# Identity multiplies on TensorE in three waits of each layer of a hybrid encoder

## The edit

At each of the three places TensorE takes a bank of its own from the list, multiplies the 128x128 float32 identity with itself into it 22, 20 or 40 times, and sets the bank free itself. Nobody reads the result. The list of jobs has six more entries, so that later jobs stand in other banks than before.

```diff
@@ schedule
         s.add(("cols", l))
+        s.add(("spin", l, "first"))
         s.add(*[("hT", l, 0, t, q) for t in range(NT) for q in range(2)])
...
+        s.add(("spin", l, "merge"))
         s.add(*[("mT", l, t, q) for t in range(NT) for q in range(2)])
...
+        s.add(("spin", l, "norm"))
         s.add(*[("hT", l, 1, t, q) for t in range(NT) for q in range(2)])
@@ constants
+SPINS = {"first": 22, "merge": 20, "norm": 40}
@@ TensorE's program
+            def spin(l, where):
+
+                n = SPINS[where]
+                o = begin(("spin", l, where))
+                for i in range(n):
+                    ins = mm(o[:, i % 4 * P:(i % 4 + 1) * P], ident[:], ident[:], True, True)
+                    if i == n - 2:
+                        ins.then_inc(S(f"bank_free{WHERE[('spin', l, where)][0]}"), 1)
+                end(ins)
...
+                spin(l, "first")
                 make_hT(0)
...
+                spin(l, "merge")
                 pe.wait_ge(S("merged_ready"), (l + 1) * 12)
...
                     token_group([("wo", l, hf, t) for t in range(NT)], mT)
+                spin(l, "norm")
                 make_hT(1)
```

## The computation

```python
# x (1, 256, 1024) float32, two layers
for layer in range(2):
    mod = silu(c) @ w_ada[layer] + b_ada[layer]
    sh1, sc1, gt1, sh2, sc2, gt2 = split(mod, 6)
    h = rms(x, g_mix[layer]) * (1 + sc1) + sh1
    # input projection, then three mixers (gated DeltaNet, mLSTM, GLA), and
    # merged = sum over g of sigmoid(h @ w_mg[g] + b_mg[g]) * (y[g] @ w_br[g])
    x = x + gt1 * (merged @ w_o[layer])
    h = rms(x, g_ffn[layer]) * (1 + sc2) + sh2
    # layer 0: SwiGLU of width 2816; layer 1: 8 SwiGLU experts of width 3584, the two best of each token
    x = x + gt2 * ffn(h)
out = rms(x, g_final)
```

## Where the time went without the edit

| | |
|---|---|
| median of 3 runs | 2201.82 us (2198.02 to 2204.18) |
| profiled execution | 2199.47 us, span 2197.7 us |
| mean granted clock | 0.948 |
| PE busy | 1972.2 us (90%) |
| DVE busy | 1395.7 us (64%) |
| ACT busy | 1136.6 us (52%) |
| chain that ended last | PE 79%, DVE 12% |
| PE idle before hT of the first norm | 6.14 us (layer 0), 6.12 us (layer 1) |
| PE idle before mT | 5.37 us, 5.01 us |
| PE idle before hT of the second norm | 10.85 us, 9.63 us |

### Its profile

How to read it: one execution, slowest core, us unless ns; L and a number is a source line. 1 busy time by engine, 2 the same in 40 slices (tenths; PEclk the granted TensorE clock), 3 DMA queues, 4 the chain that set the end, 5 groups by cost and what they waited for, 6 DMA issues and landing times.

```text
span 2197.7 us, 25597 instructions
## 1 busy us (share of the span) xinstructions
PE 1972.2 (90%) x10151; PEld 1614.0 (73%) x10151; DVE 1395.7 (64%) x1304; ACT 1136.6 (52%) x957; POOL 565.8 (26%) x200
## 2 busy tenths in 40 slices
PE   4889879969995789988987999999999999999993
PEld 0787757848883588775866888888888888888882
DVE  1568482550001567564446888888888888888884
ACT  2442314433431352314425777777777777777773
POOL 4334408847872344505840000000000000000000
PEclk9889999979998799999986999999999999999997
DMA  8326327535557424608635999999999999999991
GB/s 278 122 77 230 134 97 279 194 102 167 179 163 235 136 96 154 211 20 288 206 119 188 376 354 380 348 379 353 378 365 361 380 350 376 355 382 349 377 375 70
DMA packets 153047, 548.39 MB, mean 250 GB/s; under 512 B 18588, under 2 KB 21448, under 8 KB 109912
## 3 DMA queue, kind: packets, MB, share of 16 engines
q1 hardware_dynamic: 137136, 527.47, 65.1%
q10 hardware_dynamic: 15208, 17.11, 2.4%
q0 software_dynamic: 576, 2.10, 0.3%
HBM read 541.39 MB, written 5.24 MB: 249 GB/s over the span
## 4 chain that ended last, share of the span: by engine, by line
PE 79%; DVE 12%; ACTq 3%; issue 2%; ACT 2%; DMA 1%; POOL 1%; DVEq 0%; POOLq 0%
PE bank L660 76%; DVE work L1558 5%; ACTq L1197 2%; PE bank L664 2%; DVE work L1653 1%; DMA brt<-in_b_router_dram 1%; POOL wsplit L612 1%; DVE scal L1558 1%; DVE work L1568 0%; ACT wsplit L1158 0%; DVE scal L1756 0%; DVE xs L1558 0%; DVE hT L1558 0%; DVE mod L1562 0%; DVE st L1920 0%
## 5 line engine op out<-in xcount | busy, mean ns | idle before, releaser
L660 PE MATMUL bank<-wsplit,hT 128*128 128x512 f32 (+1 forms) x4320 | 1010.0, 391 | 2.9 <-DVEq L1605 2.1
L660 PEld LDWEIGHTS bank<-wsplit,hT 128*128 128x128 f32 x4320 | 801.8, 189 | 172.9 <-issue 5.0
L612 POOL TENSOR_TENSOR wsplit<-ring,wsplit 128x2048 fp32r<-128x2048 f32 (+1 forms) x120 | 546.1, 4570 | 574.8 <-ACT wsplit L1158 574.7
L660 PE MATMUL bank<-wsplit,act 128*128 128x512 f32 x2088 | 496.3, 395 | 8.3 <-DVEq L1605 6.2
L2097 DVE TENSOR_TENSOR wsplit<-ring,wsplit 128x2048 fp32r<-128x2048 f32 x192 | 439.1, 2292 | 90.3 <-ACT wsplit L1462 89.8
L660 PEld LDWEIGHTS bank<-wsplit,act 128*128 128x128 f32 x2088 | 393.3, 189 | 96.9 <-DVEq L1605 7.3
L1462 ACT ACTIVATE wsplit<-ring 128x2048 fp32r<-128x2048 f32 x192 | 368.3, 1919 | 149.8 <-PE bank L660 149.5
L2097 DVE TENSOR_TENSOR wsplit<-work,wsplit 128x2048 fp32r<-128x2048 f32 x144 | 330.0, 2291 | 50.5 <-ACT wsplit L1462 50.3
L1158 ACT ACTIVATE wsplit<-ring 128x2048 fp32r<-128x2048 f32 (+1 forms) x120 | 223.7, 1871 | 264.0 <-PE bank L660 167.6
L1462 ACT ACTIVATE wsplit<-work 128x2048 fp32r<-128x2048 f32 x144 | 276.2, 1919 | 104.8 <-PE bank L660 104.7
L625 POOL DMA_INDIRECT work<-expert_rows,row_no x4 | 4.1, 1035 | 1007.8 <-issue 1007.8
(11 more groups left out here) (240 smaller groups left out, 1004.7 us busy)
## 6 DMA issues: line engine op xcount, KB each, us to landing
ring<-in_w_e_dram SPq DMA_DIRECT2D x192, 1024.0 KB, 5.5
work<-in_w_e_dram SPq DMA_DIRECT2D x144, 1024.0 KB, 5.8
ring<-in_w_ada_dram SPq DMA_DIRECT2D x48, 1024.0 KB, 7.0
ring<-in_w_in_dram SPq DMA_DIRECT2D x40, 1024.0 KB, 8.4
ring<-in_w_d_dram SPq DMA_DIRECT2D x30, 1024.0 KB, 5.1
ring<-in_w_mg_dram SPq DMA_DIRECT2D x24, 1024.0 KB, 5.1
ring<-in_w_br_dram SPq DMA_DIRECT2D x12, 1024.0 KB, 5.0
ring<-in_w_o_dram SPq DMA_DIRECT2D x8, 1024.0 KB, 5.0
```

What stands on the lines that cost most here:

```text
L612: pool.tensor_tensor(w[:, 1], ring[:, n % RING, 0:kt, 0:width], w[:, 0].bitcast(F32), ALU.subtract) \
L660: return pe.matmul(o, a, b, start=start, stop=stop, skip_group_check=True, **kw)
```

## Timing with the edit

Run time stayed within half a per cent, up by 0.2%.

The kernel with the change takes 2206.11 us (median of 20 runs, 2201.8 to 2214.74) against 2201.85 us before (20 runs): a ratio of 1.002, with a 95% interval of 1.0011 to 1.0029. It is slower by some 4 us, where about 9 us less were forecast. One run wanders by several microseconds in either kernel, so a single trace tells about places, not about the total.

What follows compares the result with a forecast made beforehand. TensorE was taken to set the end, idle until VectorE and ScalarE make its next operand; 3.5 us from transposes plus 6 from products at a held clock, about 9 us saved, gave 2193 us, range 2184 to 2200.

Steps and rivals of the forecast that it cites:

- The bad case: Before the transposes: multiplies outlast the waits at half clock; with a high clock, 5.3, 4.8 and 9.6 us fit inside.
- The step that failed: At the six places: faster transposes save 3.5 us, and a clock surviving into the first products counts for 6 more.
- the second part: First products behind the transposes run fast if the clock survives the gap: about 12 us, counted at half, 6.
- the warning: Behind merged, 448 to 452 us: TensorE busy 1.91 of 4 us, then clock 0.57; faster transposes leave longer gaps.
- the estimate of 12 us for a clock that holds: Small projection 4.37 to about 2.6 us, wide products' start some 2 us back: in all about 12 us.
- the guess at the odds of its holding: Clock surviving the transposes and the 2 to 3 us gap behind them: its gain was given half its size.
- The smaller term: Transposes at the six places: about 0.5 us saved a place, 0.7 for mT, 3.5 us in all.
- The half that the prediction takes off 1.97 us: Eight transposes save half of 1.97 us; only the first bank is on the path, about 0.5 us a place.

## Looking back

### Why the prediction was wrong

**What was right.** The multiplies run at a granted clock of 1.00, at 0.23 us each (22 in 5.18 us, 20 in 4.62, 40 in 9.09), they fit into the waits, and at all six places the transposes behind them begin at 1.00. The bad case, multiplies that run at half the clock and last longer than the waits, did not come. In the kernel before, four plain multiplies of 128x128 (eight records) took 1.06 us at 1.00 (134.83 us) and 2.07 us at 0.50 (150.35 us); by that ratio the three sets would take some 10, 9 and 18 us, an estimate.

**The step that failed: a clock that lasts until the products, and what a fast start of the transposes buys.** The prediction took 3.5 us for the transposes as sure, and gave half of another 12 us to a clock that might survive until the products. In the trace of the change the second part came out at nothing. The clock did not last: it was 1.00 during the multiplies, 0.68 in the four microseconds behind the transposes, and 0.50 under the projection behind the first norm; behind the second norm it was 0.59 and then 0.50 before the products began; behind "merged" it fell when w_o had begun, and w_o took 23.86 us where it had taken 23.85. At the first norm this is worse than no multiplies. There the clock had risen while the projection ran (0.77 in 68 to 72 us); now it fell later and stayed at 0.50 for all but the last 0.4 us of it. The faster transposes also leave TensorE idle for longer, 3.63 instead of 2.75 us before the small projection; how much that adds was not tried by itself.

The fall is not certain at each place. With the multiplies in the banks of the following jobs and the gaps open, and again with those before the first norm left out, w_o of layer 0 ran at the high clock throughout (22.26 us both times). It did so too with only two multiplies at each place (22.25 us), so the multiplies cannot be credited with it.

That the fall of the clock around these gaps is the main cause of the missing gain is shown by filling them. With 6 more multiplies between the transposes of the two tiles and 12 or 13 behind the last ones, the same kernel took 2191.22 us, 0.35% less than before the change, where the change alone took 0.2% more. With the clock at 1.00 throughout, the small projection (24 multiplies of hT behind the first norm) takes 3.00 us. The prediction had about 2.6 us for that. It took 4.4 to 4.7 us in the kernels with none or two multiplies before the first norm, and 5.13, 5.33, 5.33 and 4.42 with the 22 multiplies but the gaps open.

For the filled kernel the sum of the places comes near the measured gain. This is the time from the first transpose of a place to the work behind it, before the change and with all the multiplies, gaps filled, issued into the banks of the jobs that follow, so that no job is new:

| place | until | before, us | filled, us |
|---|---|---|---|
| first norm, layer 0 | first wide product | 12.75 | 11.38 |
| first norm, layer 1 | first wide product | 12.99 | 11.38 |
| merged, layer 0 | end of w_o | 29.62 | 27.56 |
| merged, layer 1 | end of w_o | 30.72 | 27.92 |
| second norm, layer 0 | first update of x after the FFN | 197.99 | 196.12 |
| second norm, layer 1 | first expert product | 26.80 | 23.60 |

That is 12.9 us, 0.9 of it from products that start earlier at "merged"; the measured ratio of 0.9944 (0.9931 to 0.9958) is 12.3 us, between 9 and 15. Part of the agreement is luck: some 1.6 us of the gain at "merged" of layer 0 is there in the three traces with open gaps too that were named above. So the estimate of 12 us for a clock that holds was about right, and the guess at the odds of its holding was wrong. The prediction had named the warning and only halved the gain for it: between 448 and 452 us TensorE was busy for 1.91 of 4 us, and the clock then fell to 0.57 with products already running.

**The smaller term was wrong too.** The half that the prediction takes off 1.97 us was an estimate from the clock, 0.50 under these transposes before the change and hoped for at 1.00; eight of them took 1.09 us at 1.00. I had counted 0.5 us a place for the transposes of h, taking the first bank of them to be on the path; the chain of waits of the kernel before names 1.13 us of TensorE there. It is not on the path. VectorE can begin its four subtractions, one each 1.0 us, only when it has made both tiles of h; by then the first tile has been turned either way (in the first norm of layer 0 its transposes ended at 61.3 us and the first subtraction began at 62.85). From the first transpose of h to the next product it is 7.41 us before and after at the first norm, and 6.72 us before and after at the second. Only at "merged", where nothing but the transposes comes ahead of VectorE, is there a gain: 5.77 us became 5.32, and 6.12 became 5.66 in layer 1, 0.9 us in all where the prediction had 3.5 for the six places.

**What I left out: the banks.** The diff gives each set of multiplies a job and a bank of its own, and the prediction counted only multiplies. Three more jobs in layer 0 move the first product of layer 1 to a bank that VectorE sets free only when it adds the result of the FFN to x, and TensorE waits 1.57 us for it. It starts 0.8 us after VectorE's first update of x has begun (687.10 and 686.29 us) and not 0.8 us ahead of it (682.64 and 683.47 us). These products empty the buffers of the w_ada slabs, whose reload is thus late too (the first of four is issued at 688.2 us, 1.9 us behind that update, where it was issued at 683.77 us, 0.3 us behind it), and the small parameters of layer 1, which VectorE waits for, land later: 36.7 us behind the first update of x instead of 35.2. Over seven traces the stretch is 34.4 to 35.2 us with the banks of the kernel before and 36.2 to 37.0 with the six new jobs, 1.9 us apart in the mean, of which 1.6 us are left at the first transposes of layer 1. How the later reload holds up the small parameters is read from the order of the events and was not tried by itself.

**The account of the 4 us.** It closes in part only. The banks give 1.6 us. The slower projection gives about 1 us: from the first transpose of the first norm to the first wide product it is 12.9 us in the mean of six such places with none or two multiplies, and 13.4 us in the mean of four with the 22 multiplies and open gaps. "Merged" gives back 0.9 us in the start of its products. That makes 1.7 us, below the interval of the measurement (2.4 to 6.4 us); some 2.5 us I cannot place. The runs of the two halves do not place them either. With the new jobs and only two multiplies each the ratio was 1.0008 (0.9997 to 1.002). With all the multiplies and no new jobs it was 1.0013 (1.0003 to 1.0022), where the two terms above would come out even; with those before the first norm left out as well it was 0.9999 (0.9988 to 1.001). The traces do show stretches that differ by chance: between 288 and 292 us, far from any multiply that was added, the clock was 1.00 before and 0.50 after, and the stretch from the first wide product of layer 0 to the transposes of "merged" takes 371 to 377 us over the seven traces, in no order of the kernels.

### What to carry to other kernels

Filler work held the clock at all six places only where it reached up to the product that profits; look for the next gap behind the point where it ends, and fill that one as well, or leave all of them open. Half a fill moved the fall of the clock and did not pay: here it was 0.2% slower with its new jobs and 0.13% slower without them, while the whole fill was 0.35% and 0.56% faster. Filler should write into the bank that the next job opens anyway: a job of its own in a rotation of banks shifts every later one, and here one of them then waited 1.57 us.

### What the runs showed of the hardware

The clock was lost around gaps of a few microseconds. Behind the first norm of layer 0 TensorE multiplied from 54.5 to 59.7 us, did two bursts of transposes of 1.09 us each up to 63.9 us, and the clock was down to 0.50 when the next product began at 67.5 us. In the kernel with the change it was 0.50 under the first product behind all four norms (67.53, 495.16, 746.32 and 1173.03 us), and 1.00 behind all four with the gaps filled. The idleness before does not settle it alone: with the multiplies in the old banks and the gaps open, the clock fell in layer 1 only 3.4 us into a gap of 3.63, and in layer 0 not at all in the gap of 3.34 us behind "merged", where behind the first norm of the change it fell 1.6 us into a gap of 3.63.

Transposes alone were followed by a rise of the clock at one place and not at another. Before the change, after 5.37 us of idleness, 16 transposes in 3.68 us were all that TensorE did until 450.78 us, and the clock went from 0.50 in the microsecond before 448 to 1.00 in the one from 449 to 450 us. In layer 1 no rise followed the same 16 transposes in 3.67 us: it was still 0.50 in 1124 to 1128 us. What the same instructions earn is thus not the same at each place:

```profile
1120.00:1124.00 4.00, 3.67 (x16) 3.27 (x16) 1.35 (x2) 1.95 (x4) 0.00 (x0) 0.50 0.01 2
1124.00:1128.00 4.00, 1.75 (x4) 1.47 (x5) 2.64 (x4) 2.23 (x2) 1.69 (x1) 0.50 0.00 0
```

These two rows are of the kernel before. Such differences may be part of the spread of several microseconds between runs of one kernel, which was not shown; the spread is 12.9 us over the twenty runs of the change. With the gaps filled it was 3.8 us over five runs and 6.8 over six with the old banks, too few to say that a held clock makes it smaller.
